# Modulation vectors beside a gated scan: four k-blocks of 256 columns in each slot in place of eight of 128

## The chip, the core and the metric

The kernel runs on one core of one Trainium2 chip. The metric is the device time of one execution in microseconds (us). A core has a matrix engine (TensorE, PE in the rows; its weight loads are listed as PEld), a vector engine (VectorE, DVE), a scalar engine (ScalarE, ACT), a general one (GpSimd, POOL) and SyncE (SP), which here only issues DMAs. TensorE runs at one of two clocks, 1.2 or 2.4 GHz. The profile gives the clock that was granted as a share of the higher one.

## What is computed

The reference is two blocks, one behind the other, on 512 rows of 1024 values in float32. The first has a dilated-attention layer and a gated-scan layer; the second has two attention layers whose norms are modulated by a vector made from a condition. What matters here is that vector, and the scan beside which the kernel makes it:

```python
def gla_chunk_scan(q, k, v, log_f):
    """S_t = diag(f_t) S_{t-1} + k_t^T v_t ; o_t = q_t S_t."""
...
for layer in range(DEPTH):                      # DEPTH = 2, D_MODEL = 1024
    mod_x = jnp.split((jax.nn.silu(c) @ ada_w[layer] + ada_b[layer])[:, None, :], 6, axis=-1)
    mod_c = jnp.split(jax.nn.silu(c_ctx) @ ada_w[layer] + ada_b[layer], 6, axis=-1)
```

ada_w is 2 x 1024 x 6144 float32, 50 MB. Two vectors of 1024 (silu(c) and silu(c_ctx)) are multiplied with it.

## The kernel before

Each engine has its own instruction list, written out by hand and in order; semaphores tie them together. Nothing is scheduled automatically, so the order in the source is the order on each engine.

**The scan stage** is the function gated. It runs from about 860 to 1265 us. Its loop goes over h = -1 to 7, nine turns, and in each turn over s = 0 to 11, twelve slots. In turn h the scan of head h runs beside the projections of head h+1. In turn 7 there is no next head, and the slots hold products of the gate instead. A slot on TensorE is, in this order:

1. a third of a projection's products (six matmuls of 512 columns on lines L380 to L382; in turn 7 a whole gate tile of 24 matmuls in two of three slots),
2. for h >= 0 the modulation: modulation_columns for the slot before, then modulation_rows for this one,
3. for s = 0 to 7 the four products of one level of the scan (L1230), whose operands b_X VectorE makes,
4. in slots 8, 9 and 11 some transposes, the state's products and the head's output.

**The modulation** has 96 blocks, numbered n = 12h + s, one in each slot of turns 0 to 7. Block n is 128 columns of ada_w, all 1024 rows (eight k-blocks of 128 rows): 512 KB, read by one DMA of SyncE (L317) into one of three raw buffers, in runs of 128 x 4 = 512 bytes. modulation_rows (L1177) multiplies the eight k-blocks with the two columns of csT. The stationary operand has only two columns, so the four column groups of the array (tile position 0, 32, 64, 96) are used side by side: k and k+4 add up in group k % 4, in the bank ada_ps, 128 columns wide. Each plain float32 matmul is two instructions in the trace, so a block is 16 of them. ScalarE then copies the 128 x 128 sums to ada_rows (L1297). In the next slot modulation_columns (L1183) multiplies that copy with pick, a 128 x 2 matrix that adds the four groups and turns the result from rows into columns of ada_ps: the "pick".

**What ScalarE does in a turn** decides some of the waits. In every slot it does the two exponentials of one level (decay, L1274 and L1275, as long as levels are left), then the copy of the modulation, which waits for the rows of the same slot. Behind the copy in slot 3 and slot 7 comes the split of a landed weight piece (act_pump, L338, 1.48 us), whose other half VectorE does (dve_pump, L345) before it makes its next operands. In slot 4 the logarithms of the next head follow (L1312 to L1317, with two table loads). In slot 6 two exponentials of the whole head (L1301, L1303) follow.

**The raw buffers** are shared in turn by the modulation's blocks and the weight pieces of the slabs: a slab of 1024 x 384 is two pieces of 768 KB. In a turn the order is four blocks, a piece, four blocks, a piece, four blocks. A load waits until the load three places ahead of it was used up (s_ada for a block, s_lo for a piece).

The code that the change touches:

Of the kernel before, what the change touches and what calls it, by code (L numbers as in the profile page):

```python
# [12 lines left out]
ACT = mybir.ActivationFunctionType  # L13
AX = mybir.AxisListType

P = 128
# [112 lines left out]
def build(nc, A, out):  # L129
# [147 lines left out]


    order = []
    gated_slab = [n for n, j in enumerate(jobs) if j[0] == "b"][0]  # L280
# [24 lines left out]
    def load_pieces(e, upto=10 ** 6):  # L305

        while at["load"] < min(upto, len(order)):
# [6 lines left out]
            if n is None:  # L314
                view = raw[m % 3][:, 0:KD * P].rearrange("p (k n) -> p k n", n=P)
                src = A["ada_w_2"][i // 48][:, (i % 48) * P:(i % 48 + 1) * P].rearrange("(k p) n -> p k n", p=P)
                e.dma_start(view, src).then_inc(*d_raw[m % 3].up())  # L317
            else:
                _, K, N, pieces = jobs[n]
                k0, k1, segs = pieces[i]  # L320
                view = raw[m % 3][:, 0:(k1 - k0) * N].rearrange("p (k n) -> p k n", n=N)
                for c, w, src in segs:
                    e.dma_start(view[:, :, c:c + w], src).then_inc(*d_raw[m % 3].up())
# [768 lines left out]
    def gated(st, y, ymem, sgate):  # L1092
# [53 lines left out]
        ada_ps = banks[5]  # L1146
        ada_rows = [loc(f"ada_rows{i}", [P, P]) for i in range(2)]
        pick = loc("pick", [P, 2])
# [20 lines left out]
        def modulation_rows(e, n):  # L1169


            m = ada_at[n]
            w = raw[m % 3][:, 0:KD * P].rearrange("p (k n) -> p k n", n=P)
            e.wait_ge(d_raw[m % 3].sem, landed[m])
            for k in range(KD):
                g = 32 * (k % 4)
                t = e.matmul(ada_ps[g:g + 2, 0:P], csT[:, k, :], w[:, k, :], start=(k < 4), stop=(k >= 4), tile_position=(0, g))  # L1177
            t.then_inc(*s_ada.up())

        def modulation_columns(e, n):  # L1180

            e.wait_ge(*s_ar.at(n + 1))
            e.matmul(ada_ps[:, P + 2 * n:P + 2 * n + 2], ada_rows[n % 2][:, :], pick[:, :], start=True, stop=True).then_inc(*s_at.up())  # L1183

        def pe(e):
            norm_turn(e, NT, y, 0, 0)
            e.wait_ge(*s_tl.at(KD))
            for h in range(-1, AH):
                b, hq = h % 2, h + 1
                for s in range(12):  # L1190
# [20 lines left out]
                    if h >= 0:  # L1211
                        n = 12 * h + s
                        if n:
                            modulation_columns(e, n - 1)
                        else:
                            e.wait_ge(*s_pick.at(1))
                        modulation_rows(e, n)
                    if h >= 0 and s <= LAST:
# [43 lines left out]

            modulation_columns(e, 95)

        def act(e):
# [15 lines left out]
            for h in range(-1, AH):  # L1281
# [5 lines left out]
                for s in range(12):  # L1287
                    if s == 0 or (hq == AH and s == 6):
                        act_slab(e)
                    if h >= 0 and s + 2 < LAST:  # L1290
                        decay(h, s + 2)
                    if h >= 0:
                        n = 12 * h + s
                        e.wait_ge(*s_ada.at(n + 1))
                        if n >= 2:
                            e.wait_ge(*s_at.at(n - 1))
                        e.activation(ada_rows[n % 2][:, :], ada_ps[:, 0:P], ACT.Copy).then_inc(*s_ar.up())  # L1297
                    if h >= 0 and s == LAST - 1:
# [42 lines left out]
        def dve(e):  # L1341
            e.memset(ada_ps[:, 0:P], 0.0)
            e.tensor_reduce(pick[:, :], ident[:, :].rearrange("p (g r) -> p r g", r=32)[:, 0:2, :], AX.X, ALU.add).then_inc(*s_pick.up())
# [52 lines left out]
            for h in range(-1, AH):  # L1396
# [6 lines left out]
                for s in range(12):  # L1403
# [40 lines left out]
                    if h == AH - 1 and s == 4:  # L1444
                        head_norms(0)
            head_norms(1)
            e.wait_ge(*s_at.at(96))
            e.tensor_tensor(mod[:, :, :, :, :].rearrange("p l a k c -> p (l a k) c"), ada_ps[:, P:P + 192].rearrange("p (n c) -> p n c", c=2),
                            adab[:, :, :].rearrange("p l n -> p (l n)").unsqueeze(2).to_broadcast([P, 96, 2]), ALU.add)
# [989 lines left out]
```

## Time and profile before

| | us |
|---|---|
| median of 3 runs | 3429.97 (3428.33 to 3435.15) |
| the profiled execution | 3426.43 |
| its span (first to last instruction) | 3424.3 |
| scan stage with modulation, first rows to last | 905.3 to 1261.3 |
| TensorE busy in the whole span | 3091.8 (90%) |
| VectorE, ScalarE, GpSimd busy | 1563.8, 1234.8, 176.0 |
| mean granted clock | 0.965 |

In the rows, a group of instructions has its busy time, the mean duration of one and the idle time of the engine just before them, with what ended it. In a timeline a row is one instruction or several merged ones, with start, duration and, in brackets, the idle time before it and what ended that. The modelled durations of matmuls overlap, since they are pipelined; where TensorE works without a gap, the time from start to start is what one costs.

### The profile page before, as it was taken

The numbers are of one execution on the slowest core, as the hardware profiler recorded it, in microseconds if no ns is written. First come the engines' busy times: TensorE is split into PE (matmuls) and PEld (weight loads), VectorE is DVE, ScalarE is ACT, GpSimd is POOL, SyncE is SP. The second block draws the span as 40 slices with busy tenths as digits, with TensorE's granted clock in tenths as the row PEclk, the third lists the DMA queues.
The fourth block names the chain that finished last, engine by engine and source line by source line (L and its number), as shares of the span: only waits on it lengthen the run. The fifth ranks groups of instructions, "written<-read, shape, count | busy, mean of one in ns | idle before, by whom it ended". The sixth has DMA issues, their size and how long they took to land.

```text
span 3424.3 us, 48846 instructions
## 1 busy us (share of the span) xinstructions
PE 3091.8 (90%) x19960; PEld 2771.3 (81%) x19976; DVE 1563.8 (46%) x3114; ACT 1234.8 (36%) x2502; POOL 176.0 (5%) x138
## 2 busy tenths in 40 slices
PE   6999999888899967869999999999997889999997
PEld 6989999878777757868888897888886788977776
DVE  5555555444555535445555434323233544343333
ACT  3333333453455534524544323121212344332221
POOL 0000000000000020000000010102012000001111
PEclk9999999989999989989999999999999999999999
DMA  5222222222366633221111011121221100023332
GB/s 141 65 75 65 65 65 65 62 90 65 113 188 194 189 113 96 68 67 38 43 39 39 30 35 53 59 71 53 68 68 53 30 29 19 21 72 91 94 91 74
DMA packets 400621, 253.14 MB, mean 74 GB/s; under 512 B 22288, under 2 KB 385936, under 8 KB 400400
## 3 DMA queue, kind: packets, MB, share of 16 engines
q1 hardware_dynamic: 399760, 246.36, 24.6%
q0 software_dynamic: 640, 3.67, 0.3%
q8 instruction: 159, 2.61, 0.3%
q14 instruction: 62, 0.51, 0.0%
HBM read 247.89 MB, written 2.10 MB: 73 GB/s over the span
## 4 chain that ended last, share of the span: by engine, by line
PE 46%; DVE 6%; ACT 2%; issue 2%; DMA 0%; POOLq 0%; POOL 0%; DVEq 0%; SPq 0%; ACTq 0%
PE scores L380 5%; PE scores L382 5%; PE scores L381 5%; PE proj L380 5%; PE proj L382 5%; PE proj L381 5%; PE outp L1686 2%; PE outp L1960 2%; PE scores L1670 1%; PE proj L419 1%; PE tr L380 1%; PE tr L382 1%; PE tr L381 1%; PE outp L380 1%; PE outp L382 1%
## 5 line engine op out<-in xcount | busy, mean ns | idle before, releaser
L380 PE MATMUL proj<-slab_hi,hx_hi 128*128 128x384 f32 (+1 forms) x1640 | 569.4, 347 | 68.6 <-DVE slab_lo L345 35.3
L345 DVE TENSOR_TENSOR slab_lo<-raw,slab_hi 128x1536 fp32r<-128x1536 f32 (+2 forms) x276 | 424.6, 1552 | 335.2 <-ACT slab_hi L338 334.4
L382 PE MATMUL proj<-slab_hi,hx_lo 128*128 128x384 f32 (+1 forms) x1640 | 546.9, 333 | 0.0
L381 PE MATMUL proj<-slab_lo,hx_hi 128*128 128x384 f32 (+1 forms) x1640 | 546.6, 333 | 0.0
L338 ACT ACTIVATE slab_hi<-raw 128x1536 fp32r<-128x1536 f32 (+2 forms) x276 | 348.9, 1290 | 354.8 <-PE scores L382 168.1
L380 PEld LDWEIGHTS proj<-slab_hi,hx_hi 128*128 128x128 f32 x1640 | 316.9, 193 | 72.1 <-issue 22.4
L381 PEld LDWEIGHTS proj<-slab_lo,hx_hi 128*128 128x128 f32 x1640 | 317.1, 193 | 0.3
L382 PEld LDWEIGHTS proj<-slab_hi,hx_lo 128*128 128x128 f32 x1640 | 315.8, 193 | 0.0
L380 PE MATMUL proj<-hx_hi,slab_hi 128*128 128x512 f32 x480 | 197.7, 412 | 3.7 <-DVE hx_lo L445 2.4
L382 PE MATMUL proj<-hx_hi,slab_lo 128*128 128x512 f32 x480 | 188.9, 394 | 0.0
L381 PE MATMUL proj<-hx_lo,slab_hi 128*128 128x512 f32 x480 | 188.6, 393 | 0.0
L2283 ACT ACTIVATE f_gh<-s_y 128x512 fp32r<-128x512 f32 x66 | 37.0, 560 | 310.5 <-DVE s_y L2301 310.5
L1551 POOL TENSOR_TENSOR x<-x,s_y 128x512 f32<-128x512 f32 x64 | 98.8, 1544 | 802.2 <-DVE s_y L1547 802.2
L380 PE MATMUL scores<-hx_hi,slab_hi 128*128 128x512 f32 x336 | 130.9, 390 | 0.0
L382 PE MATMUL scores<-hx_hi,slab_lo 128*128 128x512 f32 x336 | 130.8, 389 | 0.0
L381 PE MATMUL scores<-hx_lo,slab_hi 128*128 128x512 f32 x336 | 130.7, 389 | 0.0
L380 PEld LDWEIGHTS proj<-hx_hi,slab_hi 128*128 128x128 f32 x480 | 91.4, 190 | 23.0 <-DVE hx_lo L2178 2.7
L382 PEld LDWEIGHTS proj<-hx_hi,slab_lo 128*128 128x128 f32 x480 | 91.0, 190 | 20.3
L675 ACT ACTIVATE a_qk_raw<-proj 128x256 f32<-128x256 f32 x96 | 36.9, 384 | 194.8 <-PE proj L382 194.8
L381 PEld LDWEIGHTS proj<-hx_lo,slab_hi 128*128 128x128 f32 x480 | 91.5, 191 | 15.6
L380 PE MATMUL scores<-slab_hi,f_gh 128*128 128x512 f32 x220 | 88.4, 402 | 11.7 <-DVE f_gl L2303 11.7
L2301 DVE TENSOR_TENSOR s_y<-s_y,scores 128x512 f32<-128x512 f32 (+1 forms) x33 | 19.5, 591 | 173.3 <-PE scores L382 173.3
(555 smaller groups left out, 6725.2 us busy)
## 6 DMA issues: line engine op xcount, KB each, us to landing
raw<-in_ada_w SPq DMA_DIRECT2D x96, 512.0 KB, 4.4
raw<-in_ffn_w SPq DMA_DIRECT2D x176, 256.0 KB, 3.4
raw<-in_w_in_a SPq DMA_DIRECT2D x146, 256.0 KB, 3.5
raw<-in_ffn_w SPq DMA_DIRECT2D x24, 768.0 KB, 5.5
raw<-in_w_in_b SPq DMA_DIRECT2D x50, 256.0 KB, 3.7
raw<-in_w_in_ab SPq DMA_DIRECT2D x48, 256.0 KB, 3.4
raw<-in_w_in_a SPq DMA_DIRECT2D x10, 768.0 KB, 4.6
raw<-in_w_in_b SPq DMA_DIRECT2D x10, 768.0 KB, 4.7
```

The source lines that it names most:

```text
L338: e.activation(hi, src, ACT.Copy).then_inc(*s_hi.up())
L345: e.tensor_tensor(lo, src, hi.bitcast(F32), ALU.subtract).then_inc(*s_lo.up())
L380: e.matmul(dst, lh, rh, start=first, stop=False)
L381: e.matmul(dst, lh, rl, start=False, stop=False)
L382: return e.matmul(dst, ll, rh, start=False, stop=last)
L419: e.matmul(bank[:, 0:P], ones[:, :], ident[:, :], start=True, stop=True)
L675: e.activation(raw_[:, i, :, :].rearrange("p a d -> p (a d)"), proj_ps[p % 2][:, 0:256], ACT.Copy)
L1551: e.tensor_tensor(dst, dst, gtmp[:, n % 2, 0:dst.shape[-1]], ALU.add).then_inc(*s_gad.up())
L1670: t = e.matmul(score_ps[a][:, c0:c0 + cw], qkT[b][half(a), 0, of(i)], qkT[b][half(a), 1, k0 + c0:k0 + c0 + cw], start=True, stop=True)
L1686: t = e.matmul(out_ps[:, cols], probsT[a][:, of(c)], vN[b][:, k0 + c, cols], start=(c == 0), stop=(c == w - 1))
L1960: t = e.matmul(out_ps[:, half(a)], probsT[a][:, of(c)], vN[b][:, m, :], start=(c == 0), stop=(c == len(blocks) - 1))
L2283: e.activation(gh[:, n, c0:c0 + width], h_, ACT.Copy).then_inc(*s_th.up())
```

## The change

A slot takes four k-blocks of 256 columns instead of eight of 128. An even slot takes the first four k-blocks (rows 0 to 511 of ada_w) of a pair of column blocks and opens the four sums; the odd slot behind it takes the last four and closes them. So ScalarE copies once in every second slot, 128 x 256, and the two picks of a pair stand together, in the even slot that follows. The DMA of a slot still brings 512 KB, now in runs of 1024 bytes.

```diff
 load_pieces
-                view = raw[m % 3][:, 0:KD * P].rearrange("p (k n) -> p k n", n=P)
-                src = A["ada_w_2"][i // 48][:, (i % 48) * P:(i % 48 + 1) * P].rearrange("(k p) n -> p k n", p=P)
+                view = raw[m % 3][:, 0:KD * P].rearrange("p (k n) -> p k n", n=2 * P)
+                pair, half = i // 2, i % 2
+                src = A["ada_w_2"][pair // 24][half * 4 * P:(half + 1) * 4 * P, (pair % 24) * 2 * P:(pair % 24 + 1) * 2 * P].rearrange("(k p) n -> p k n", p=P)
 modulation_rows
-            for k in range(KD):
-                g = 32 * (k % 4)
-                t = e.matmul(ada_ps[g:g + 2, 0:P], csT[:, k, :], w[:, k, :], start=(k < 4), stop=(k >= 4), tile_position=(0, g))
+            for k in range(4):
+                g = 32 * k
+                t = e.matmul(ada_ps[g:g + 2, 0:2 * P], csT[:, 4 * half + k, :], w[:, k, :], start=(half == 0), stop=(half == 1), tile_position=(0, g))
             t.then_inc(*s_ada.up())
-        def modulation_columns(e, n):
-            e.wait_ge(*s_ar.at(n + 1))
-            e.matmul(ada_ps[:, P + 2 * n:P + 2 * n + 2], ada_rows[n % 2][:, :], pick[:, :], start=True, stop=True).then_inc(*s_at.up())
+        def modulation_columns(e, pair):
+            e.wait_ge(*s_ar.at(pair + 1))
+            for n in (2 * pair, 2 * pair + 1):
+                rows = ada_rows[pair % 2][:, n % 2 * P:n % 2 * P + P]
+                t = e.matmul(ada_ps[:, 2 * P + 2 * n:2 * P + 2 * n + 2], rows, pick[:, :], start=True, stop=True)
+            t.then_inc(*s_at.up())
 pe
-                        if n:
-                            modulation_columns(e, n - 1)
-                        else:
+                        if n == 0:
                             e.wait_ge(*s_pick.at(1))
+                        elif n % 2 == 0:
+                            modulation_columns(e, n // 2 - 1)
                         modulation_rows(e, n)
 act
-                    if h >= 0:
-                        n = 12 * h + s
-                        e.wait_ge(*s_ada.at(n + 1))
-                        if n >= 2:
-                            e.wait_ge(*s_at.at(n - 1))
-                        e.activation(ada_rows[n % 2][:, :], ada_ps[:, 0:P], ACT.Copy).then_inc(*s_ar.up())
+                    if h >= 0 and s % 2 == 1:
+                        pair = 6 * h + s // 2
+                        e.wait_ge(*s_ada.at(2 * pair + 2))
+                        if pair >= 2:
+                            e.wait_ge(*s_at.at(pair - 1))
+                        e.activation(ada_rows[pair % 2][:, :], ada_ps[:, 0:2 * P], ACT.Copy).then_inc(*s_ar.up())
```

The rest follows from it: the clearing of ada_ps is 256 columns wide, the turned results stand 256 columns into the bank instead of 128, and the last pick is of pair 47.

On TensorE, in turn 3 slot 5, the list before has a pick (L1183) and eight matmuls of 128 columns (L1177) between the last projection matmul and the level's products (L1230):

```order
4526 L382 MATMUL proj1<-hx_hi,slab_lo0 128x512
4527 L1183 MATMUL scores1<-b_pick,b_ada_rows0 128x2
4528 L1177 MATMUL scores1<-raw2,csT 2x128 x8
4529 L1230 MATMUL scores1<-b_X2 128x128 x4
4530 L380 MATMUL proj1<-hx_hi,slab_hi0 128x512
```

In the changed kernel the same slot 5 of TensorE (its lines have moved by two to five: L384 was L382, L1179 was L1177, L1235 was L1230) reads:

```order
4505 L383 MATMUL proj1<-hx_lo,slab_hi0 128x512
4506 L384 MATMUL proj1<-hx_hi,slab_lo0 128x512
4507 L1179 MATMUL scores1<-raw2,csT 2x256 x4
4508 L1235 MATMUL scores1<-b_X2 128x128 x4
4509 L382 MATMUL proj1<-hx_hi,slab_hi0 128x512
```

and slot 6 behind it, on TensorE, in the changed kernel (L1187 is the pick):

```order
4514 L384 MATMUL proj1<-hx_hi,slab_lo0 128x512
4515 L1187 MATMUL scores1<-b_pick,b_ada_rows0 128x2 x2
4516 L1179 MATMUL scores1<-raw0,csT 2x256 x4
4517 L1235 MATMUL scores0<-b_X0 128x128 x4
4518 L382 MATMUL proj1<-hx_hi,slab_hi0 128x512
```

The odd slot has lost its pick, and the even slot has two.

On ScalarE, from slot 3 to slot 5 of turn 3, before (L1297 is the modulation's copy, L338 the split of a piece, L1274 and L1275 the last level's exponentials, L1312 to L1317 the logarithms of the next head):

```order
683 L1297 ACTIVATE b_ada_rows1<-scores1 128x128 [waits modulation_turned,ada_product_done]
684 L338 ACTIVATE slab_hi1<-raw0 128x1536 [waits product_done,raw0_in]
685 L1274 ACTIVATE b_E0<-b_E0 128x256 [waits level_differences]
686 L1275 ACTIVATE b_E0<-b_E0 128x256
687 L1297 ACTIVATE b_ada_rows0<-scores1 128x128 [waits modulation_turned,ada_product_done]
688 L1312 ACTIVATE b_kT0<-b_kT0 128x512 [waits forget_out]
689 L1315 ACT_TABLE_LOAD
690 L1315 ACTIVATE b_G0<-b_kT0,ones 128x512 [waits act_step]
691 L1316 ACTIVATE l1_ymem<-b_kT0,ones,b_lb 128x512
692 L1317 ACT_TABLE_LOAD
693 L1317 ACTIVATE l1_ymem<-b_G0 128x512 [waits act_step]
694 L1297 ACTIVATE b_ada_rows1<-scores1 128x128 [waits modulation_turned,ada_product_done]
```

and in the changed kernel:

```order
663 L1302 ACTIVATE b_ada_rows1<-scores1 128x256 [waits modulation_turned,ada_product_done]
664 L340 ACTIVATE slab_hi1<-raw0 128x1536 [waits product_done,raw0_in]
665 L1279 ACTIVATE b_E0<-b_E0 128x256 [waits level_differences]
666 L1280 ACTIVATE b_E0<-b_E0 128x256
667 L1317 ACTIVATE b_kT0<-b_kT0 128x512 [waits forget_out]
668 L1320 ACT_TABLE_LOAD
669 L1320 ACTIVATE b_G0<-b_kT0,ones 128x512 [waits act_step]
670 L1321 ACTIVATE l1_ymem<-b_kT0,ones,b_lb 128x512
671 L1322 ACT_TABLE_LOAD
672 L1322 ACTIVATE l1_ymem<-b_G0 128x512 [waits act_step]
673 L1302 ACTIVATE b_ada_rows0<-scores1 128x256 [waits modulation_turned,ada_product_done]
```

The copy of slot 4 is gone; those of slots 3 and 5 stay where they were and are twice as wide.

## Rows read from the trace of the kernel before

**Rows 1.** The page: busy time of the engines over the whole span.
```profile
PE 3091.8 (90%) x19960; PEld 2771.3 (81%) x19976; DVE 1563.8 (46%) x3114; ACT 1234.8 (36%) x2502; POOL 176.0 (5%) x138
```

**Rows 2.** Groups by line and shape, scan stage: xcount | busy us, mean ns | idle before, releaser.
```profile
L1177 PE MATMUL scores<-raw,csT 128*2 128x128 f32 x1536 | 59.8, 274 | 1.5 <-DMA raw<-in_ada_w 1.2
...
L1297 ACT ACTIVATE b_ada_rows<-scores 128x128 f32<-128x128 f32 x96 | 26.1, 272 | 110.6 <-PE scores L1177 109.8
```

**Rows 3.** Who waited for whom, scan stage: total us, times, longest us.
```profile
PEld scores L1183 <- ACT b_ada_rows L1297: 22.1, 15, 2.4
...
PEld scores L1177 <- DMA raw<-in_ada_w: 2.0, 6, 0.5
```

**Rows 4.** Timeline of TensorE, turn 3, slots 4 to 6: start us, duration us, instruction.
```profile
1045.23 0.39 PE L382 MATMUL proj<-hx_hi,slab_lo 128*128 128x512 f32 x1
1045.46 0.28 PE L1183 MATMUL scores<-b_pick,b_ada_rows 128*128 128x2 f32 x2
1045.66 0.62 PE L1177 MATMUL scores<-raw,csT 128*2 128x128 f32 x16
1046.21 1.16 PE L1230 MATMUL scores<-b_X 128*128 128x128 f32 x8
...
1049.00 0.38 PE L1183 MATMUL scores<-b_pick,b_ada_rows 128*128 128x2 f32 x2 [0.23 <-ACT b_ada_rows L1297]
...
1054.37 0.38 PE L1183 MATMUL scores<-b_pick,b_ada_rows 128*128 128x2 f32 x2 [1.95 <-ACT b_ada_rows L1297]
```

**Rows 5.** Timeline of ScalarE, turn 3, slots 3 to 5.
```profile
1043.21 0.28 ACT L1297 ACTIVATE b_ada_rows<-scores 128x128 f32<-128x128 f32 x1 [1.13 <-PE scores L1177]
1043.38 1.48 ACT L338 ACTIVATE slab_hi<-raw 128x1536 fp32r<-128x1536 f32 x1
1048.03 0.44 ACT L1274 ACTIVATE b_E<-b_E 128x256 f32<-128x256 f32 x1 [3.17 <-DVE b_E L1366]
...
1048.69 0.25 ACT L1297 ACTIVATE b_ada_rows<-scores 128x128 f32<-128x128 f32 x1
1048.85 0.61 ACT L1312 ACTIVATE b_kT<-b_kT 128x512 f32<-128x512 f32 x1
...
1054.05 0.26 ACT L1297 ACTIVATE b_ada_rows<-scores 128x128 f32<-128x128 f32 x1
```

**Rows 6.** Timeline of VectorE, turn 3, slot 3.
```profile
1044.96 1.76 DVE L345 TENSOR_TENSOR slab_lo<-raw,slab_hi 128x1536 fp32r<-128x1536 f32 x1 [1.76 <-ACT slab_hi L338]
```

**Rows 7.** Timeline of TensorE, turn 0, slot 0, which has no pick.
```profile
904.99 0.39 PE L382 MATMUL proj<-hx_hi,slab_lo 128*128 128x512 f32 x1
905.31 0.62 PE L1177 MATMUL scores<-raw,csT 128*2 128x128 f32 x16
```

**Rows 8.** Timeline of TensorE, turn 3, slot 0.
```profile
1033.61 1.16 PE L1230 MATMUL scores<-b_X 128*128 128x128 f32 x8 [1.35 <-DVE b_X L1377]
```

**Rows 9.** Groups by line and shape, whole span: small and wide plain float32 products, a wider copy.
```profile
L1686 PE MATMUL outp<-ab_v,ab_probsT 128*128 128x64 f32 x448 | 55.0, 277 | 0.0
...
L1670 PE MATMUL scores<-ab_qkT 64*128 64x256 f32 x192 | 31.1, 392 | 0.2 <-ACT ab_probsT L1741 0.2
```

**Rows 10.** The page's costliest groups: ScalarE's copy of 256 columns out of PSUM.
```profile
L675 ACT ACTIVATE a_qk_raw<-proj 128x256 f32<-128x256 f32 x96 | 36.9, 384 | 194.8 <-PE proj L382 194.8
```

**Rows 11.** Stretches behind the pick of slot 6: busy us of PE, PEld, DVE, ACT, POOL, granted clock, DMA.
```profile
971.50:974.65 3.15, 3.15 (x12) 2.57 (x11) 2.46 (x5) 1.39 (x5) 0.00 (x0) 0.50 0.60 166
...
1054.68:1057.82 3.14, 3.14 (x33) 2.63 (x32) 1.23 (x3) 1.96 (x6) 0.00 (x0) 1.00 0.40 115
```

**Rows 12.** The page's DMA issues: count, KB each, median us from issue to landing.
```profile
raw<-in_ada_w SPq DMA_DIRECT2D x96, 512.0 KB, 4.4
...
raw<-in_w_in_b SPq DMA_DIRECT2D x10, 768.0 KB, 4.7
```

**Rows 13.** Timeline of ScalarE and TensorE, turn 7, before slot 6's gate product.
```profile
1230.46 1.48 ACT L338 ACTIVATE slab_hi<-raw 128x1536 fp32r<-128x1536 f32 x1 [6.37 <-DMA raw<-in_w_in_b]
...
1234.46 0.69 PE L380 MATMUL proj<-slab_hi,hx_hi 128*128 128x384 f32 x1 [9.63 <-DVE slab_lo L345]
```

More of the change, by code:

```diff
@@ L1146, in gated @@
         ada_ps = banks[5]
-        ada_rows = [loc(f"ada_rows{i}", [P, P]) for i in range(2)]
+        ada_rows = [loc(f"ada_rows{i}", [P, 2 * P]) for i in range(2)]
         pick = loc("pick", [P, 2])
@@ L1169, in modulation_rows @@
         def modulation_rows(e, n):
-            m = ada_at[n]
-            w = raw[m % 3][:, 0:KD * P].rearrange("p (k n) -> p k n", n=P)
+            m, half = ada_at[n], n % 2
+            w = raw[m % 3][:, 0:KD * P].rearrange("p (k n) -> p k n", n=2 * P)
             e.wait_ge(d_raw[m % 3].sem, landed[m])
-            for k in range(KD):
-                g = 32 * (k % 4)
-                t = e.matmul(ada_ps[g:g + 2, 0:P], csT[:, k, :], w[:, k, :], start=(k < 4), stop=(k >= 4), tile_position=(0, g))
+            for k in range(4):
+                g = 32 * k
+                t = e.matmul(ada_ps[g:g + 2, 0:2 * P], csT[:, 4 * half + k, :], w[:, k, :], start=(half == 0), stop=(half == 1), tile_position=(0, g))
             t.then_inc(*s_ada.up())
-        def modulation_columns(e, n):
-            e.wait_ge(*s_ar.at(n + 1))
-            e.matmul(ada_ps[:, P + 2 * n:P + 2 * n + 2], ada_rows[n % 2][:, :], pick[:, :], start=True, stop=True).then_inc(*s_at.up())
+        def modulation_columns(e, pair):
[4 more added lines that the diff above has]
+            t.then_inc(*s_at.up())
         def pe(e):
@@ L1261, in pe @@
                         t.then_inc(*s_o.up())
-            modulation_columns(e, 95)
+            modulation_columns(e, 47)
         def act(e):
@@ L1341, in dve @@
         def dve(e):
-            e.memset(ada_ps[:, 0:P], 0.0)
+            e.memset(ada_ps[:, 0:2 * P], 0.0)
             e.tensor_reduce(pick[:, :], ident[:, :].rearrange("p (g r) -> p r g", r=32)[:, 0:2, :], AX.X, ALU.add).then_inc(*s_pick.up())
@@ L1446, in dve @@
             head_norms(1)
-            e.wait_ge(*s_at.at(96))
-            e.tensor_tensor(mod[:, :, :, :, :].rearrange("p l a k c -> p (l a k) c"), ada_ps[:, P:P + 192].rearrange("p (n c) -> p n c", c=2),
+            e.wait_ge(*s_at.at(48))
+            e.tensor_tensor(mod[:, :, :, :, :].rearrange("p l a k c -> p (l a k) c"), ada_ps[:, 2 * P:2 * P + 192].rearrange("p (n c) -> p n c", c=2),
                             adab[:, :, :].rearrange("p l n -> p (l n)").unsqueeze(2).to_broadcast([P, 96, 2]), ALU.add)
```

## The prediction

> **What bounds the kernel now.** I read the page first: TensorE is busy for 3091.8 us, 90% of the span, and no other engine reaches half [rows 1]. So the change can only pay where TensorE waits, or where it does less work. Next, the groups of the scan stage: the modulation's rows take 59.8 us of TensorE in 1536 instructions, and ScalarE's copies 26.1 us in 96, with 109.8 us of ScalarE's waiting for those rows [rows 2]. That waiting costs nothing by itself, since ScalarE is not the bound. The waits view names what does cost: the picks wait 22.1 us in 15 places for ScalarE's copy, and the rows 2.0 us in 6 places for their DMA [rows 3].
>
> The timelines show where those 15 places are. In each of turns 0 to 6, TensorE idles before the pick of slot 5 (0.23 us in the row) and of slot 6 (1.95 us) [rows 4]; that makes 14. The true price comes from the starts. A slot that does not wait is 3.14 us long, as the second stretch of rows 11 shows, which goes from the rows of slot 6 to those of slot 7. From pick to pick it is 3.54 us (1045.46 to 1049.00) and 5.37 us (to 1054.37), and a pick that had to wait stands 0.31 us ahead of its rows instead of 0.20 [rows 4, 11]. So TensorE loses 0.40 + 0.11 = 0.51 us in slot 5 and 2.23 us in slot 6, 2.74 us a turn.
>
> **Who makes it wait.** In rows 5 the chain can be followed. ScalarE copies in slot 3 as soon as the rows of slot 3 are there (1043.21, after 1.13 us of waiting for TensorE). Behind that copy it splits the piece (1043.38). VectorE splits the other half (1044.96, it waited for ScalarE) [rows 6]; only then come its differences for the last level, for which ScalarE waits 3.17 us (1048.03). Then come the copy of slot 4 (1048.69), five operations and table loads of the next head (1048.85 to 1054.05), and the copy of slot 5 (1054.05), for which the pick at 1054.37 waits. So this is one chain of 11.2 us from TensorE's rows of slot 3 to its pick in slot 6, and it has two visits of TensorE on its way. One further wait stands in slot 0: 1.35 us for VectorE's operands [rows 8], six times like this and once shorter. It starts from the head's output in slot 11, and no copy lies in it.
>
> **The change, part by part.**
>
> *Rows.* Streamed columns stay the same: 8 x 128 before, 4 x 256 after. From rows to level takes 0.55 us (1045.66 to 1046.21) [rows 4], in which each of four groups passes 2 k-blocks x 2 instructions. A plain float32 product of 128 columns lasts 274 ns [rows 2] and one of 256 columns 392 ns [rows 9], 118 ns more for 128 columns; four times 0.11 us is most of the 0.55. Twice 0.22 is the same. I put this at 0. Bounds: -0.05 us a slot, if the number of weight changes counts, to +0.05.
>
> *Picks.* Their number stays 96, but they stand in pairs. What one costs before: last projection matmul to rows is 0.43 us with a pick (1045.23 to 1045.66) [rows 4] and 0.32 us without (904.99 to 905.31) [rows 7]. So a lone pick costs 0.11 us, less than the 0.20 us between its own start and the rows, for some of that is spent without a pick too. The second pick of a pair has no such cover. It costs between 0.20 us, by that distance, and 0.25 us, two instructions of 55.0/448 = 0.123 us, as the 64-column products with 128-column weights show [rows 9]; I take 0.22. So an even slot pays 0.33 us for its pair, where two slots paid 0.22 before.
>
> The Trainium skill, in "TensorEngine Tiling (Array Packing)", Key Properties, says that changing the tiling mode drains the engine, and the 0.32 us without a pick, against 0.23 us from the last projection matmul to a pick (1045.23 to 1045.46), fits it. Each slot keeps its switch after the change; if the switch were all that counts and picks were free around it, the pairing would cost nothing, and the sum would be 3 us lower.
>
> *In one of turns 0 to 6*, from level to level:
> - slots 1 to 3: three picks of 0.11 go, one pair of 0.33 comes: 0.
> - slots 4 and 5: hidden under the chain above. TensorE's wait for the copy of slot 4 (0.51 us) goes, but the pick of slot 6 still waits for the end of the chain. Slot 6's wait takes that 0.51 us over.
> - the chain itself: the copies of slots 3 and 5 grow from 272 to 384 ns [rows 2, 10], +0.11 each, and the copy of slot 4 leaves, -0.16 (1048.69 to 1048.85) [rows 5]: +0.06.
> - slot 6: the second pick stands behind the wait, with nothing to hide it: +0.22.
> - slots 7 to 11: five picks (0.55) go, two pairs (0.66) come: +0.11.
> - slot 0: its second pick lies under the 1.35 us wait: 0. If that wait were gone, +0.22.
>
> That is 0.39 us a turn, 2.7 us for seven.
>
> *Turn 7* has no logarithms and no such chain. Slots 0, 4 and 6 each carry a second pick in the open, and slots 7 to 11 pay as before: 0.22 + (0.33 - 0.22) + 0.22 + 0.11 = 0.7 us.
>
> *DMA.* 512 KB in 1024-byte runs instead of 512-byte ones. No row has this load. The nearest are 512 KB in 4.4 us and 768 KB in 1536-byte runs in 4.7 us [rows 12]: longer runs move more per us, and the blocks may land some tenths earlier. The waits are 2.0 us in 6 places, a third of a microsecond each [rows 3]. I let them go: -2.0 us (bounds 0 and -2.0). In turn 7 TensorE waits 9.63 us for the gate's second piece, whose load ScalarE awaits 6.37 us [rows 13], with a block's load just ahead of it in the same queue. I give 0.3 us there (bounds 0 and -0.7).
>
> The Trainium skill, in "DMA: Bandwidth & Descriptors", in its table of key figures, sets line rate from 512 bytes on. By it the longer runs bring nothing; that is a rival below.
>
> *Clock.* Behind slot 6's wait the granted clock is 0.50 in three of the seven turns and 1.00 in four; one of each is shown [rows 11]. At the lower of the two levels 3.15 us pass with about half the work, so a drop costs 1.5 us. The changed wait is longer: 2.74 us in one piece, less the 0.11 us of the pick that leaves slot 5, plus 0.22 us less for the pair in slot 4: about 2.7 to 2.8 us, against 2.23 us now. I expect one drop more, +1.5 us (bounds -4.5, all three gone, and +6, all seven).
>
> **Sum.** 2.7 + 0.7 - 2.0 - 0.3 + 1.5 = +2.6 us. The profiled execution took 3426.43 us (span 3424.3 us), so its like after the change is 3429.0 us. It lies 3.5 us below the median of the runs; on the median the sum gives 3432.6 us, 0.08% up.
>
> **Rivals.**
> 1. *The clock falls behind every joined wait.* Place: slot 6 of turns 0 to 6. Price: 1.5 us for each of four more turns, 6 us, with the 1.1 us of the other terms: +7.1 us, 3437.1 us, over the bound for slower. For it speaks that the longer idle time stands in one piece; against it, that four turns with 2.2 us kept the clock. It decides from the point at which six of seven turns drop. 0.17.
> 2. *Longer runs bring nothing* (the rule of 512 bytes). The DMA terms go to 0: 3434.9 us. 0.17.
> 3. *The visits were the cost.* ScalarE waits 1.13 us for TensorE before the copy of slot 3 [rows 5]. If ScalarE, no longer called in even slots, gets through slots 3 to 5 without a loss of that kind, slot 6's wait shrinks by as much: 7 x 1.13 = 7.9 us, and 3429.97 + 3.4 - 7.9 - 2.3 = 3423.2 us; with one clock drop less 3421.7 us. Against it: the chain's first copy stays in an odd slot, behind TensorE's rows, and further down ScalarE idled 3.17 us for VectorE, not for TensorE. 0.12.
> 4. *Four groups do not run side by side at 256 columns*, and a block costs 8 x 0.22 us instead of 0.55: over +1 us in 96 slots, +100 us and more. The 16 instructions of a block now take 0.62 us together while one lasts 274 ns [rows 2, 4], so they do overlap, and nothing in the width should end it. 0.02.
>
> The forecast, with one or two drops more, has 0.52.
>
> **How the numbers follow.** A measurement of this kernel tells about 0.2% (6.9 us) from no change. Faster by more than that (under 3423.1 us) needs the half of rival 3 in which the clock drops less often too: 0.07. Slower by more (over 3436.8 us): rival 1 in most of its cases, 4, and a little of 2: 0.19. Between: 0.74. The range for 8 in 10 goes from 3424 us (short of rival 3's own time; the forecast with all drops gone, 3432.6 - 1.5 - 4.5 = 3426.6 us, lies inside) to 3440 us (rival 1 with DMA terms at 0 and the upper pick price).
>
> **What would show each step.** A row of L1179 still 0.55 us ahead of the level: rows right. Last projection matmul to rows 0.32 us in odd slots, 0.65 in even ones: picks right; 0.43 in even ones would say that the pair is free. No wait in slot 5 and a bracket of about 2.4 to 2.5 us at the pick of slot 6, with the pick 11.9 us behind the rows of slot 3: the chain right; a pick that comes 0.5 us sooner says rival 3. No row of L1179 waiting for its DMA, and under 4.4 us to landing: DMA right. The count of turns with a clock of 0.50 behind slot 6 decides between forecast and rival 1. The prediction is wrong above all if something outside the scan stage moves, since all of the sum lies in it.

## The result, and the profile after

The changed kernel took 3439.29 us (median of 17 runs, 3433.20 to 3453.51) against 3431.70 us of the kernel before (17 runs, 3424.77 to 3435.93). The ratio is 1.0029, with a 95% interval of 1.0019 to 1.0039: slower by 0.29%, about 10 us by the ratio and 7.6 us by the medians. The forecast was 3432.6 us and no measurable change; the median lies just inside the stated range, which ended at 3440 us. The profiled execution took 3440.01 us, with a span of 3438.2 us against 3424.3 us before.

The groups of the scan stage in the changed kernel, by line and shape (L1179 are the rows, L1187 the picks, L1302 the copies):

```profile
L1179 PE MATMUL scores<-raw,csT 128*2 128x256 f32 x768 | 60.3, 387 | 1.2 <-DMA raw<-in_ada_w 1.0
L1187 PEld LDWEIGHTS scores<-b_pick,b_ada_rows 128*128 128x128 f32 x192 | 29.2, 198 | 22.7 <-ACT b_ada_rows L1302 20.0
...
L1302 ACT ACTIVATE b_ada_rows<-scores 128x256 f32<-128x256 f32 x48 | 18.1, 378 | 100.9 <-PE scores L1179 100.9
```

Against [rows 2, 3]: half the instructions of the rows, the same busy time (60.3 for 59.8 us), 8 us of ScalarE's work less. The picks wait 20.0 us instead of 22.1. Nothing here costs 10 us.

The waits view counts the places, and that is the first trace of the cause:

```profile
PEld scores L1187 <- ACT b_ada_rows L1302: 20.0, 7, 2.9
...
PEld scores L1179 <- DMA raw<-in_ada_w: 2.0, 3, 1.1
```

Where 15 places shared 22.1 us, 7 places now share 20.0: one wait in each of turns 0 to 6, up to 2.9 us long. The timeline of TensorE in turn 3, slots 4 to 7, where the clock stayed up, answers to [rows 4]:

```profile
1049.81 0.39 PE L384 MATMUL proj<-hx_hi,slab_lo 128*128 128x512 f32 x1
1050.04 0.50 PE L1187 MATMUL scores<-b_pick,b_ada_rows 128*128 128x2 f32 x4
1050.47 0.61 PE L1179 MATMUL scores<-raw,csT 128*2 128x256 f32 x8
1051.01 1.16 PE L1235 MATMUL scores<-b_X 128*128 128x128 f32 x8
...
1053.16 0.40 PE L384 MATMUL proj<-hx_hi,slab_lo 128*128 128x512 f32 x1
1053.49 0.61 PE L1179 MATMUL scores<-raw,csT 128*2 128x256 f32 x8
...
1059.00 0.61 PE L1187 MATMUL scores<-b_pick,b_ada_rows 128*128 128x2 f32 x4 [2.41 <-ACT b_ada_rows L1302]
1059.53 0.61 PE L1179 MATMUL scores<-raw,csT 128*2 128x256 f32 x8
...
1062.55 0.61 PE L1179 MATMUL scores<-raw,csT 128*2 128x256 f32 x8
```

Here each term of the forecast can be read. Rows to level: 0.54 us (1050.47 to 1051.01), as before. Last projection matmul to rows: 0.66 us with a pair (1049.81 to 1050.47), 0.33 us without (1053.16 to 1053.49). No wait in slot 5. The pick of slot 6 idles 2.41 us, where it idled 1.95. From these rows to those of slot 7 it is 3.02 us.

The same two slots in turn 5:

```profile
1143.54 1.01 PE L1187 MATMUL scores<-b_pick,b_ada_rows 128*128 128x2 f32 x4 [2.40 <-ACT b_ada_rows L1302]
1144.48 1.03 PE L1179 MATMUL scores<-raw,csT 128*2 128x256 f32 x8
1145.45 2.08 PE L1235 MATMUL scores<-b_X 128*128 128x128 f32 x8
...
1150.01 0.61 PE L1179 MATMUL scores<-raw,csT 128*2 128x256 f32 x8
```

The wait is equally long, but pick to rows now takes 0.94 us instead of 0.53, and rows to rows 5.53 us instead of 3.02: 2.9 us lost in one turn. The stretches behind the wait, for turns 0 to 6, with the granted clock in the column before the DMA share (turns 2 and 3 stay at the higher clock):

```profile
928.20:934.90 6.70, 6.67 (x30) 4.67 (x34) 4.53 (x7) 1.66 (x5) 0.00 (x0) 0.50 0.25 80
972.60:979.30 6.70, 6.52 (x30) 4.61 (x34) 4.53 (x7) 1.81 (x6) 0.00 (x0) 0.50 0.26 80
1017.60:1021.00 3.40, 3.40 (x26) 2.44 (x26) 2.60 (x5) 1.50 (x5) 0.00 (x0) 1.00 0.32 89
1059.10:1062.50 3.40, 3.40 (x26) 2.46 (x26) 2.56 (x5) 1.53 (x5) 0.00 (x0) 1.00 0.36 86
1102.30:1105.60 3.30, 3.30 (x15) 2.26 (x17) 3.27 (x5) 0.00 (x0) 0.00 (x0) 0.50 0.49 159
1143.30:1149.90 6.60, 6.36 (x26) 4.56 (x26) 4.54 (x7) 1.87 (x6) 0.00 (x0) 0.50 0.25 79
1191.10:1194.00 2.90, 2.90 (x9) 1.92 (x7) 2.87 (x5) 0.00 (x0) 0.00 (x0) 0.50 0.62 181
```

Five turns of seven run at the lower of the two levels. From edge to edge, which is a little more than the stretches shown, the clock is down for 6.8 us in three of them and for 3.4 us in two; in the kernel before it was three turns of 3.4 us each, one of which [rows 11] shows. In turn 5 the clock is already at 0.50 at 1143.30, ahead of the pick at 1143.54, so it fell while the engine still waited, 0.3 us before the wait's end; in turns 0 and 1 it fell 0.05 and 0.2 us before it. By the rows' starts the five lose 2.9, 2.9, 1.5, 2.9 and 1.5 us, 11.7 us, against 4.7 us before.

The stage from the first rows to the head's output behind the last rows, with its mean granted clock, first in the changed kernel, then in the kernel before:

```profile
906.67:1270.29 363.62, 331.25 (x2358) 247.07 (x2357) 189.34 (x335) 158.03 (x355) 16.02 (x12) 0.95 0.56 173
```

```profile
905.31:1261.06 355.75, 320.63 (x3128) 268.15 (x3127) 188.61 (x335) 164.31 (x403) 15.18 (x12) 0.97 0.63 177
```

7.9 us more, of which the clock by the count above is 7.0. The rest of the difference of the two profiled executions (13.9 us) lies outside the stage, 1.4 us ahead of it and some 5 us behind, where both kernels run the same code. That part is spread between executions: over the fourteen traces of this case, what lies behind the stage takes 2161 to 2177 us, in no order by kernel. So I take the ratio for the size of the change.

The other executions speak for the clock too. Over the 17 of the changed kernel its mean was 0.957 to 0.963, and the longest (3453.51 us) had the lowest; it was 0.962 to 0.966 in the 28 executions of the kernel before that went beside warm_after, on another chip.

### The profile page after: what moved, and what is told of

Its sections match the earlier page's. It is cut to its first block, busy times and chain, and to the rows that moved or that the text cites. A ratio compares the mean times of both kernels' runs of the same rounds, so it can differ in the third digit from the quotient of the medians.

```text
span 3438.2 us, 47230 instructions
## 1 busy us (share of the span) xinstructions
PE 3111.8 (91%) x19208; PEld 2757.9 (80%) x19208; DVE 1565.4 (46%) x3114; ACT 1229.1 (36%) x2454; POOL 176.8 (5%) x138
## 4 chain that ended last, share of the span: by engine, by line
PE 45%; DVE 6%; ACT 2%; issue 2%; DMA 0%; POOLq 0%; POOL 0%; DVEq 0%; SPq 0%; ACTq 0%
PE scores L382 5%; PE scores L384 5%; PE scores L383 5%; PE proj L382 5%; PE proj L383 5%; PE proj L384 5%; PE outp L1691 2%; PE outp L1965 2%; PE scores L1675 1%; PE proj L421 1%; PE tr L382 1%; PE tr L384 1%; PE tr L383 1%; PE outp L382 1%; PE outp L384 1%
## 5 line engine op out<-in xcount | busy, mean ns | idle before, releaser
L382 PE MATMUL proj<-slab_hi,hx_hi 128*128 128x384 f32 (+1 forms) x1640 | 570.4, 348 | 65.4 <-DVE slab_lo L347 33.1
L384 PE MATMUL proj<-slab_hi,hx_lo 128*128 128x384 f32 (+1 forms) x1640 | 547.9, 334 | 0.0
L382 PEld LDWEIGHTS proj<-slab_hi,hx_hi 128*128 128x128 f32 x1640 | 317.4, 194 | 68.8 <-issue 22.0
L384 PEld LDWEIGHTS proj<-slab_hi,hx_lo 128*128 128x128 f32 x1640 | 316.4, 193 | 0.0
L382 PE MATMUL proj<-hx_hi,slab_hi 128*128 128x512 f32 x480 | 199.2, 415 | 2.6 <-DVE hx_lo L447 1.9
L384 PE MATMUL proj<-hx_hi,slab_lo 128*128 128x512 f32 x480 | 191.2, 398 | 0.0
L382 PE MATMUL scores<-hx_hi,slab_hi 128*128 128x512 f32 x336 | 130.9, 390 | 0.0
L384 PE MATMUL scores<-hx_hi,slab_lo 128*128 128x512 f32 x336 | 130.8, 389 | 0.0
L382 PEld LDWEIGHTS proj<-hx_hi,slab_hi 128*128 128x128 f32 x480 | 92.5, 193 | 22.7 <-issue 4.0
L384 PEld LDWEIGHTS proj<-hx_hi,slab_lo 128*128 128x128 f32 x480 | 92.0, 192 | 20.5
L382 PE MATMUL scores<-slab_hi,f_gh 128*128 128x512 f32 x220 | 87.6, 398 | 11.7 <-DVE f_gl L2308 11.7
```

The lines of the kernel that those rows point to most:

```text
L382: e.matmul(dst, lh, rh, start=first, stop=False)
L384: return e.matmul(dst, ll, rh, start=False, stop=last)
```

## The experiments

Each was run beside the kernel before on its own chip (the four from warm_after to short_runs on one, the next four on a second, the last four on a third), so ratios are to be compared, not times. A run has five to twelve executions; what is said of slots and clocks comes from the one that was profiled. Two theories stood against each other. **Clock**: the change joins two waits into one, and behind the joined wait TensorE's clock falls in more turns and for longer. **Work**: second picks, wider copies and a longer chain add up to it, and the clock is incidental.

| run | median us | before | ratio | 95% interval |
|---|---|---|---|---|
| the change (first chip) | 3439.29 | 3431.70 | 1.0029 | 1.0019 to 1.0039 |
| warm_after | 3426.61 | 3427.32 | 1.0001 | 0.9992 to 1.0010 |
| warm_before | 3426.26 | 3427.32 | 0.9995 | 0.9987 to 1.0004 |
| one_pick | 3430.61 | 3427.32 | 1.0009 | 0.9999 to 1.0019 |
| short_runs | 3436.05 | 3427.32 | 1.0026 | 1.0014 to 1.0037 |
| longer_wait_before | 3438.11 | 3430.36 | 1.0020 | 1.0008 to 1.0032 |
| few_dummies | 3432.24 | 3430.36 | 0.9999 | 0.9987 to 1.0010 |
| pump_first | 3417.68 | 3430.36 | 0.9953 | 0.9936 to 0.9970 |
| early_copy | 3414.77 | 3430.36 | 0.9948 | 0.9929 to 0.9966 |
| after_again | 3442.48 | 3429.05 | 1.0039 | 1.0021 to 1.0057 |
| longer_warm | 3431.89 | 3429.05 | 1.0004 | 0.9996 to 1.0013 |
| longer_picks | 3439.47 | 3429.05 | 1.0032 | 1.0020 to 1.0044 |
| early_copy_before | 3417.88 | 3429.05 | 0.9963 | 0.9951 to 0.9975 |

### Fill the wait

warm_after, the changed kernel:

```diff
                         n = 12 * h + s
+                        if s == 6 and hq < AH:
+                            if h:
+                                e.wait_ge(*s_oe.at(h))
+                            keep_busy(e, 10, out_ps)
                         if n == 0:
```

> The changed kernel with ten dummy products (ones times ident, 128 columns, into the idle output bank) on TensorE ahead of the picks of slot 6 in turns 0 to 6, about 2.2 us of the 2.4 us that TensorE idles there. They add no work that anyone waits for and keep the engine going. Clock theory (the change costs because the joined wait lets the clock fall in more turns and for longer): no stretch of 0.50 behind slot 6 any more, and by the slots of the changed profile (turns 0, 1, 5 lose 2.9 us each, 4 and 6 lose 1.5 us each) about 12 us less than the changed kernel: 3426 to 3429 us, so at or under the kernel before. Work theory (second picks, wider copies and a longer chain cost the 7.6 us, the clock is incidental): 3438 us or more, since the dummies end just ahead of the pick.

warm_before is the same edit, with eight dummies, in the kernel before:

> The kernel before with eight such dummies (1.76 us) in the 1.95 us wait of slot 6. Clock theory: its three drops (1.5 us each) go, 3427 us, and the two kernels come to within 1 to 2 us of each other once both are kept warm. Work theory: the gap of 7.6 us between the two stays, so 3431 us here.

The changed kernel's 1.0029 became 1.0001, and 0.9995 came of the kernel before. So the clock is worth 0.0028 (9.6 us) in the changed kernel and 0.0005 (1.7 us) in the other, and what is left between the two when both are kept warm is 0.0006, 2 us, with intervals of 3 us on each side. That is the clock theory's result: the work theory asked for a ratio of 1.0018 or more in warm_after, which its interval doesn't reach. For the kernel before, 1.7 us is less than the three drops of its trace (4.7 us by the starts), though its interval reaches 4.5 us. The waits view of warm_after shows that the wait was filled and not moved:

```profile
PEld scores L1187 <- ACT b_ada_rows L1306: 2.7, 7, 0.4
```

From rows to rows, slot 6 is 6.04 us there in turns 0 to 5 and slot 7 3.02 us: the wait costs what it did, and only the drops are gone. The stage, between the same two points as above, in warm_after and then in warm_before:

```profile
906.77:1258.28 351.51, 333.43 (x2498) 254.50 (x2497) 189.28 (x335) 158.13 (x355) 16.16 (x12) 0.99 0.58 179
```

```profile
905.53:1257.48 351.95, 328.77 (x3240) 278.37 (x3239) 188.02 (x335) 164.33 (x403) 15.34 (x12) 0.99 0.65 179
```

The same length within 1 us. Against the changed kernel's 363.62 us that is 12.1 us less, and its five drops cost 11.7.

few_dummies uses three dummies in place of ten:

> The changed kernel with three dummy products instead of ten ahead of the picks of slot 6: 0.66 us of the 2.4 us wait are filled and 1.75 us stay idle, less than in the kernel before. Clock theory: at most three turns with a drop, and short ones; 7 to 10 us less than the changed kernel, so from 0 to 3 us over the kernel before. If only full cover helps, it stays near the changed kernel, 7 us over.

0.9999: as good as the full cover, as far as intervals of 3 to 4 us can tell. In its trace 1.74 us stay idle, and two turns drop, each for 3.4 us. So there is no need to fill the whole wait; going from 2.41 to 1.74 us took off most of the loss, if not all.

### The prices of picks and of runs

one_pick leaves out the second pick of each pair:

```diff
-            for n in (2 * pair, 2 * pair + 1):
+            for n in (2 * pair,):
```

> The changed kernel without the second pick of each pair: half of the modulation's columns are left out. By my prices (0.22 us for a second pick, hidden in slot 0 of turns 1 to 6 and under the chain in slot 4 of turns 0 to 6, so open in 35 of 48 places) 7.7 us less than the changed kernel, the clock drops as they are: 3431.6 us. If a second pick hides behind its neighbour (0.11 us), 4 us less. If pairs cost nothing, no difference.

1.0009 against 1.0029 is 6.9 us less; 7.7 was expected, 4 if half hidden. On the trace, slot 8 falls from 3.36 to 3.13 us: 0.23 us for a second pick. The price was right by the slots; the ratio alone, with 5 us either way, can't tell it from half of it. The profile still has four turns with the lower clock. One of them, turn 3, is a long one: the wait is 2.63 us here, a single pick stands behind it, and the clock is down for 6.8 us:

```profile
1052.67:1059.50 6.83, 6.19 (x28) 4.24 (x32) 4.53 (x7) 2.27 (x7) 0.00 (x0) 0.50 0.26 79
```

short_runs reads a block by two DMAs of 128 columns:

```diff
-                e.dma_start(view, src).then_inc(*d_raw[m % 3].up())
+                for c in range(2):
+                    e.dma_start(view[:, :, c * P:(c + 1) * P], src[:, :, c * P:(c + 1) * P]).then_inc(*d_raw[m % 3].up())
```

> The changed kernel with each block read by two DMAs of 128 columns, so in runs of 512 bytes again, the rest as it is. If the longer runs bring what I gave them (landing in 3.9 us instead of 4.4 us, no waits of the rows but one), the waits come back: 2 us more, 3441 us, and a landing of 4.4 us or more. If longer runs bring nothing to the time: 3439 us.

1.0026: nothing that can be told from the changed kernel. The rows wait 4.0 us for their DMA in seven places in it, against 2.0 us in three, so the expected 2 us may be there, but the interval (4 us each way) doesn't show them. Its two DMAs of a block are listed one by one, 256 KB in 3.3 us, so the expected landing of a whole block can't be read from it. The landing of a block in the changed kernel:

```profile
raw<-in_ada_w SPq DMA_DIRECT2D x96, 512.0 KB, 3.9
```

0.5 us sooner than in [rows 12]. The other traces agree: 3.8 to 4.3 us in the kernels with runs of 1024 bytes, 4.3 to 4.5 us in those with 512. The rows' waits came to 2.0 us as before, half of it for one late block of turn 5. They differ more between executions than between the two forms (0.4 to 2.9 us in the wide kernels, 0.8 to 3.7 us in the narrow ones, the two with the early copy left out), so no gain in time is shown. The rule cited ahead of the result (the Trainium skill, "DMA: Bandwidth & Descriptors", the table of "Specifications": line rate from 512 bytes on) fits the kernel's time here. By it alone the landing shouldn't have become shorter, and it did.

### Lengthen the wait in the kernel before

longer_wait_before:

```diff
+                        kept(e.activation(rr[:, :], ee[:, :], ACT.Ln, bias=ones[:, 0:1]))
                         e.activation(rr[:, :], ee[:, :], ACT.Ln, bias=ones[:, 0:1])
```

> The kernel before with the first logarithm of the next head (L1315) done twice on ScalarE, so that the chain to the pick of slot 6 is 0.6 to 0.8 us longer and that wait grows from 1.95 to 2.6 to 2.7 us; rows, picks, copies and DMA as before. The longer wait itself costs 7 x 0.7 = 4.9 us. Clock theory: the clock drops come in more turns and last longer, as in the changed kernel, 5 to 8 us on top, so 10 to 13 us over the kernel before. Work theory: 5 us over it and no more.

6.9 us over the kernel before, not 10 to 13. Slot 6 is 6.12 us instead of 5.37, so 5.3 us are the direct price. Four turns drop, each for 3.4 us, and each drop begins 1.0 us or more behind the pick. The wait's length alone did less than I had expected of it. To weigh this I ran three more, on another chip.

> The changed kernel itself, as the measure for the other three on the same chip: 7 to 10 us over the kernel before (0.2 to 0.3%), of which the clock is 8 to 10 us by the warm run.

The changed kernel again: 1.0039, its interval overlapping the first. Its trace has five drops, as the first had, but in other turns (0, 1, 2, 3 and 6), and two long ones instead of three; they cost 10.4 us by the starts. Which turn drops, and for how long, differs between executions of one kernel.

longer_warm puts eleven dummies into that longer wait:

> The kernel before with the logarithm done twice (longer wait in slot 6, 2.7 us) and eleven dummy products, 2.4 us, in that wait. The direct price of the longer chain is 7 x 0.75 = 5.3 us by slot 6 of its trace (6.12 us instead of 5.37). If the clock costs something in the run without the dummies (6.9 us over the kernel before, less 5.3 us, and the 1.7 us that the kernel before loses itself), this one lies 3 us under it, 3 to 4 us over the kernel before. If a longer wait costs as much clock as in the changed kernel, the direct price must be smaller and this one lies near the kernel before, 0 to 1 us over it.

1.0004 against 1.0020, on different chips: 5.5 us of clock in longer_wait_before (6.3 us by the starts of its trace), against 1.7 us in the kernel before and 9.6 us in the changed one. Between the two readings that I had set (3 to 4 us over, or 0 to 1), it came out at 1.4 us over, nearer the second: the direct price by the slots was not seen in full. So a longer wait does cost clock in a kernel with narrow rows and single picks, by an amount known to about 5 us.

longer_picks does the pick of slot 6 twice as well:

> The kernel before with the logarithm done twice and the pick of slot 6 done twice, so that behind a wait of 2.7 us two picks stand as in the changed kernel. Direct price over the run with the longer wait alone: 7 x 0.22 = 1.5 us. If only the length of the wait decides on the clock, 1.5 us more than that run, 8 to 9 us over the kernel before. If the picks, which keep TensorE occupied with two columns each, count as idle for the clock, more turns drop, some for 6.8 us instead of 3.4 us as in the changed kernel, and it lies 13 to 16 us over the kernel before.

1.0032, 4 us over longer_wait_before, of which 1.5 us are direct; the intervals overlap, and 11 us over the kernel before lies between the 8 to 9 and the 13 to 16 expected. In its trace six turns drop (four in the run without the second pick), two of them for 6.8 us; these two, a little inside their edges:

```profile
929.70:936.30 6.60, 6.21 (x34) 5.15 (x35) 2.91 (x5) 2.29 (x8) 0.00 (x0) 0.50 0.30 84
1192.50:1199.00 6.50, 5.88 (x33) 4.86 (x34) 2.58 (x5) 2.52 (x8) 0.00 (x0) 0.50 0.28 81
```

It would be easy to lay this on the second pick, but the traces don't bear that out. The two long drops began 0.5 and 0.7 us before the first of the two picks (at 930.09 and 1193.12), so the pick behind that wait can't have started them, and one_pick had a long drop with a single pick. What the second pick costs in clock is not shown.

Together the traces show a plainer pattern. Of the 33 drops behind slot 6's wait, in the eight traces that have any, the nine that began before the pick lasted 6.8 us, and so did one that began 0.2 us behind it. The other 23 began 0.3 us or more behind the pick and lasted 3.4 us. A long drop cost 2.7 to 3.1 us, a short one 1.4 to 1.6. By the wait:

| trace | wait of slot 6, us | drops (long ones) | cost by the starts, us |
|---|---|---|---|
| few_dummies | 1.74 | 2 (0) | 3.1 |
| the kernel before | 1.95 | 3 (0) | 4.7 |
| the changed kernel | 2.40 | 5 (3) | 11.7 |
| after_again | 2.40 | 5 (2) | 10.4 |
| short_runs | 2.40 | 4 (2) | 9.2 |
| one_pick | 2.63 | 4 (1) | 7.4 |
| longer_wait_before | 2.71 | 4 (0) | 6.3 |
| longer_picks | 2.7 | 6 (2) | 11.9 |

From 1.95 us down the drops are few and short. From 2.4 us up they are more, some of them long, but within that group the cost doesn't grow with the wait: where a drop falls decides, and one trace of each says little about the average.

### Take the wait away

pump_first exchanges two steps of ScalarE in slot 3:

```diff
+                    if h >= 0 and s == 3:
+                        act_pump(e)
                     if h >= 0 and s % 2 == 1:
                         pair = 6 * h + s // 2
...
-                    if s in (3, 11) or (hq < AH and s == 7):
+                    if (s == 3 and h < 0) or s == 11 or (hq < AH and s == 7):
                         act_pump(e)
```

> The changed kernel with one exchange on ScalarE: in slot 3 the split of the landed piece comes ahead of the modulation's copy instead of behind it, so the chain no longer starts from TensorE's rows. By the changed profile ScalarE idles 1.09 us ahead of that copy and the copy takes 0.28 us: the wait of slot 6 falls from 2.4 to 1.0 to 1.1 us, 1.4 us less in each of seven turns, and the clock holds. With both kernels warm equal to the kernel before without its drops: 10 + 9.6 us less than the changed kernel, so 9 to 10 us under the warm one, 13 us under the kernel before. If the chain starts somewhere else (VectorE, the piece's DMA), nothing changes but the order.

0.9953: 16 us under the kernel before (10 to 22 by its interval), 13 were expected. Slot 6 is 4.58 us in four turns (4.63, 5.32 and 4.69 in the others) instead of 6.04, and no turn drops. So in the changed kernel the chain does begin with the copy of slot 3 and its wait for TensorE's rows; how much of the gain is the shorter wait and how much the clock, the trace gives as 9.4 us by slot 6 and 11.7 us of drops, against the changed kernel.

early_copy moves the copy of slot 5 between the two logarithms:

```diff
                         e.activation(rr[:, :], ee[:, :], ACT.Ln, bias=ones[:, 0:1])
+                        if h >= 0:
+                            modulation_copy(h, 5)
```

> The changed kernel with the copy of slot 5 put between the two logarithms of slot 4 on ScalarE, some 2.7 us earlier in the chain than before, when the rows of slot 5 have just come. The pick of slot 6 then has to wait for little or nothing, slot 6 goes from 6.04 us to about 3.4 us, 7 x 2.6 = 18 us, and the clock drops of these turns go (12 us by the warm run): 25 to 30 us less than the changed kernel, 18 to 22 us under the kernel before. If TensorE then waits for VectorE or for the whole head's exponentials instead, part of the 18 us comes back in slots 6 to 9.

0.9948, 17.8 us under the kernel before (12 to 24 by its interval): the low end of what was expected. No turn drops. Slot 6 takes 3.40 us. Some of the gain comes back in slot 10, which grew from 3.5 us to between 4.2 and 5.1 us. Its rows now wait for the block's DMA, which could start only when the weight piece of slot 7 was split (the waits of early_copy):

```profile
PEld scores L1179 <- DMA raw<-in_ada_w: 9.5, 11, 1.6
```

The order of ScalarE in that run, turn 3 slots 4 and 5; compare [rows 5]:

```profile
1042.53 0.61 ACT L1320 ACTIVATE b_kT<-b_kT 128x512 f32<-128x512 f32 x1
1043.16 1.28 ACT L1323 ACT_TABLE_LOAD   x1
1044.45 0.72 ACT L1323 ACTIVATE b_G<-b_kT,ones 128x512 f32<-128x512 f32 x1
1045.08 0.36 ACT L1287 ACTIVATE b_ada_rows<-scores 128x256 f32<-128x256 f32 x1
1045.35 0.80 ACT L1326 ACTIVATE l_ymem<-b_kT,ones,b_lb 128x512 f32<-128x512 f32 x1
```

early_copy_before is the same edit to the kernel before, in its narrow form:

> The kernel before with the copy of slot 5 between the two logarithms of slot 4, as in the run early_copy. Slot 6 goes from 5.37 us to about 3.1 to 3.2 us, 15.5 us in seven turns, with the 1.7 us of clock: 17 us under the kernel before, as much as the same edit to the changed kernel (17.8 us). Then the wide blocks and the pairs bring nothing of themselves. If the pairs had a worth that the chain hid, this one would stay behind early_copy by more than 3 us.

0.9963, 12.7 us under, where 17 were expected. Slot 6 is 3.14 us, and no turn drops; slot 10 grew to 4.6 to 5.0 us there too, by 1.2 us a turn, 9 us in all, where its rows wait for the block's DMA (9.8 us in seven places). That is more than the part that is missing. The intervals of the two edits overlap (0.9951 to 0.9975 and 0.9929 to 0.9966, on two chips), so it is not shown that the wide blocks are worth anything once the wait is gone.

## Why the prediction was wrong

**Right, by their prices.** Rows at 0: 0.54 us against 0.55, and busy time equal. A lone pick 0.11 us, a pair 0.33: measured 0.33 us without and 0.66 us with a pair, so the pair costs 0.33, and the second pick 0.22 to 0.23 by one_pick. Odd slots fell from 3.14 to 3.02 us and even ones rose to 3.36. The second pick of slot 0 is hidden: its wait went from 1.35 to 1.14 us [rows 8]. The joined wait: rows of slot 3 to rows of slot 6 are 12.42 us (1047.11 to 1059.53) against 12.16, +0.26, where 0.06 + 0.22 was forecast, and the pick stands 11.89 us behind the rows of slot 3, where 11.9 was forecast and 11.85 was measured before (the 11.2 us of the prediction counts from ScalarE's copy, not from the rows); the wait of slot 5 was indeed handed to slot 6, whose bracket of 2.41 us stands in the 2.4 to 2.5 announced. By the warm runs, all these terms with the DMA's leave 2 us (4 us either way), by the stage in the two traces 0.9 us (7.9 less 7.0); the sum of them was 1.1.

**Wrong: the clock, sized at +1.5 us.** This is the term that failed. The prediction said: "a drop costs 1.5 us" and "I expect one drop more". Both halves were short. Five turns dropped instead of four (and four or five in the other traces with wide blocks and nothing in the wait). And three of the five cost 2.9 us each: in them the clock fell before the wait was over, and pick, rows, level and all of slot 7 ran at the lower level. No turn of the kernel before had shown this, since its drops began 0.3, 1.4 and 1.6 us behind the pick, and I took their price as fixed. By the slots the term was +7.0 us in the profiled execution, by the warm runs 9.6 - 1.7 = 7.9 us (5 us either way). The time came near that of rival 1 (3437.1 us, chance 0.17), but by luck and not by its mechanism: it was priced at 1.5 us a turn and put the turns at seven, and by its own sign, six of seven turns, it did not occur. That the bound of +6 us lay under the +7.0 us that five turns brought comes from the same error, and that 3439.29 us lies inside the stated range is luck too: the upper end was set by rival 1 with seven short drops and the other terms at their upper bounds.

**The DMA's -2.0 us** was not found. The two loads of [rows 12] differ in size as well as in their runs, so they couldn't show what longer runs bring. Here the waits came to 2.0 us in three places instead of six, one of them 1.1 us long in the turn whose slots 6 and 7 had been slow. Turn 7's -0.3 us isn't shown either: slot 6 took 16.55 us instead of 17.30 in the first pair of traces, but over all of them it takes 16.3 to 17.3 us with narrow blocks and 16.5 to 17.6 with wide ones.

**Rival 3**, that ScalarE's visits to TensorE were the cost, was wrong for this change for the reason given: the chain's first copy stayed where it was. It points at the cure all the same: pump_first takes that visit off the chain and gains 16 us on the kernel before.

## What to carry to other kernels

Two short waits of the matrix engine are not the same as one of their sum: when an edit takes away the first of two on the same chain, the second takes it over, and the clock can fall more often, and while the engine still waits. Follow the chain back from the wait that is left, and move the step that lies needlessly in it (here a copy that stood behind two logarithms and two table loads it had nothing to do with): that gave 13 us in the kernel before and 18 us in the changed one (two chips, overlapping intervals), where halving the number of copies gave nothing. And price a clock drop by how long it can last from where in the wait it starts, not by the mildest one seen.

## What had not been expected of the hardware

- A drop of the granted clock that began before the end of the wait lasted 6.8 us and cost 2.7 to 2.9 us (nine of nine, in five traces); of the 24 that began behind the pick, all but one lasted 3.4 us and cost about 1.5 us.
- Ten products that compute nothing, put into the wait of the changed kernel, recovered 9.6 us, and eleven in the kernel with the longer wait 5.5 us; eight in the kernel before recovered 1.7 us, which its interval doesn't tell from nothing. Three were about as good as ten in the changed kernel (1.74 us idle instead of 2.41).
- Lengthening the wait to 2.71 us in a kernel with narrow rows and one pick cost less clock (5.5 us) than 2.41 us in the changed kernel (9.6 us). The intervals, of about 5 us, leave open how much of this is chance.
